# Merge and feed-forward weights stored and loaded by column chunks

## What was changed

On the host, the five matrices are laid out so that each group of 128 output columns is one block of 128 rows, with all of the contraction chunks for those columns side by side in a row. GpSimd loads the merge's three matrices in four chunks of 1, 1, 2 and 4 column groups, and the feed-forward's gate and up matrices in seven chunks of 1, 1, 2, 3, 4, 5 and 6; each chunk has its own semaphore, which all matrices of the chunk increase. TensorE waits for a chunk's semaphore where it first uses the chunk. A load's rows are 2,048 elements for the gate matrix (as before), 1,024 instead of 2,048 for glu, 256 instead of 1,024 for attention, and 1,024 instead of 2,816 for feed-forward gate and up. The bytes, the matmuls and their order are the same. The output weights of the merge and the down weights are loaded as before.

```diff
@@ -37,6 +37,9 @@
     return out
 
 
+
+DCHUNKS = ((0, 1), (1, 2), (2, 4), (4, 8))
+FCHUNKS = ((0, 1), (1, 2), (2, 4), (4, 7), (7, 11), (11, 16), (16, 22))
 BLOCKS = attention_blocks()
 NBLK = len(BLOCKS)
 
@@ -79,11 +82,11 @@
     wqkv = din("wqkv", [3, D, 768])
     wu = din("wu", [D, 512])
     wgate = din("wgate", [D, 2048])
-    wglu = din("wglu", [512, 2048])
-    wao = din("wao", [256, D])
+    wglu = din("wglu", [D, 1024])
+    wao = din("wao", [D, 256])
     wout = din("wout", [D, D])
-    wfg = din("wfg", [D, DFF])
-    wfu = din("wfu", [D, DFF])
+    wfg = din("wfg", [DFF, D])
+    wfu = din("wfu", [DFF, D])
     wfd = din("wfd", [DFF, D])
     gains = din("gains", [3, D])
     a_re = din("a_re", [32, 64])
@@ -239,11 +242,11 @@
 
     md_ = Arena(nc, mix.at)
     wgt = md_.take("wgt", [128, 8 * 2048], BF16)
-    WG3 = wgt[:].rearrange("p (k c) -> p k c", k=8)
+    WG5 = wgt[:].rearrange("p (d k i c) -> p d k i c", d=8, k=8, i=2)
     wgl = md_.take("wgl", [128, 4 * 2048], BF16)
-    WL3 = wgl[:].rearrange("p (k c) -> p k c", k=4)
+    WL5 = wgl[:].rearrange("p (d k i c) -> p d k i c", d=8, k=4, i=2)
     waos = md_.take("waos", [128, 2 * D], BF16)
-    WA3 = waos[:].rearrange("p (k c) -> p k c", k=2)
+    WA4 = waos[:].rearrange("p (d k c) -> p d k c", d=8, k=2)
     wos = md_.take("wos", [128, 8 * D], BF16)
     WO3 = wos[:].rearrange("p (k c) -> p k c", k=8)
     mrg = md_.take("mrg", [128, 8 * 512], BF16)
@@ -259,8 +262,8 @@
     wgs = ff.take("wgs", [128, 8 * DFF], BF16)
     wus2 = ff.take("wus2", [128, 8 * DFF], BF16)
     wds = ff.take("wds", [128, NFC * D], BF16)
-    WGF = wgs[:].rearrange("p (k c) -> p k c", k=8)
-    WUF = wus2[:].rearrange("p (k c) -> p k c", k=8)
+    WGF = wgs[:].rearrange("p (n k c) -> p n k c", n=NFC, k=8)
+    WUF = wus2[:].rearrange("p (n k c) -> p n k c", n=NFC, k=8)
     WDF = wds[:].rearrange("p (k c) -> p k c", k=NFC)
     xf = [ff.take(f"xf{i}", [128, D], F32) for i in range(2)]
     xr = [ff.take(f"xr{i}", [128, D], F32) for i in range(2)]
@@ -1032,11 +1035,10 @@
 
     def pool_merge(p, q):
         after_ssm(p, q)
-        for i in range(2):
-            p.dma_start(out=WG3[:, i * 4:(i + 1) * 4, :],
-                        in_=wgate[i * 512:(i + 1) * 512].rearrange("(k p) c -> p k c", p=128)).then_inc(sem("w_gate"), 16)
-        p.dma_start(out=WL3, in_=wglu.rearrange("(k p) c -> p k c", p=128)).then_inc(sem("w_glu"), 16)
-        p.dma_start(out=WA3, in_=wao.rearrange("(k p) c -> p k c", p=128)).then_inc(sem("w_ao"), 16)
+        for i, (lo, hi) in enumerate(DCHUNKS):
+            for (dst, src, w) in ((wgt, wgate, 2048), (wgl, wglu, 1024), (waos, wao, 256)):
+                p.dma_start(out=dst[:, lo * w:hi * w].rearrange("p (d c) -> p d c", c=w),
+                            in_=src[lo * 128:hi * 128, :].rearrange("(d p) c -> p d c", p=128)).then_inc(sem(f"w_d{i}"), 16)
         p.dma_start(out=WO3, in_=wout.rearrange("(k p) c -> p k c", p=128)).then_inc(sem("w_out"), 16)
 
     def pe_merge(pe, q):
@@ -1045,37 +1047,34 @@
             tsl = slice(tb * 512, (tb + 1) * 512)
             for dc in range(8):
                 n = q * 32 + tb * 8 + dc
-                c0 = slice(dc * 128, (dc + 1) * 128)
-                c1 = slice(1024 + dc * 128, 1024 + (dc + 1) * 128)
-                if tb == 0 and dc == 0:
-                    pe.wait_ge(sem("w_gate"), 32 * (q + 1))
+                if tb == 0:
+                    for i, (lo, _) in enumerate(DCHUNKS):
+                        if dc == lo:
+                            pe.wait_ge(sem(f"w_d{i}"), 48 * (q + 1))
                 if n:
                     pe.wait_ge(sem("d_sA"), n)
                 for kc in range(8):
-                    t = pe.matmul(banks[0][:, :], lhsT=WG3[:, kc, c0], rhs=H3[:, kc, tsl], start=kc == 0, stop=kc == 7)
+                    t = pe.matmul(banks[0][:, :], lhsT=WG5[:, dc, kc, 0, :], rhs=H3[:, kc, tsl], start=kc == 0, stop=kc == 7)
                 t.then_inc(sem("d_g0"), 1)
                 if n:
                     pe.wait_ge(sem("d_sB"), n)
                 for kc in range(8):
-                    t = pe.matmul(banks[1][:, :], lhsT=WG3[:, kc, c1], rhs=H3[:, kc, tsl], start=kc == 0, stop=kc == 7)
+                    t = pe.matmul(banks[1][:, :], lhsT=WG5[:, dc, kc, 1, :], rhs=H3[:, kc, tsl], start=kc == 0, stop=kc == 7)
                 t.then_inc(sem("d_g1"), 1)
-                if tb == 0 and dc == 0:
-                    pe.wait_ge(sem("w_ao"), 16 * (q + 1))
-                    pe.wait_ge(sem("w_glu"), 16 * (q + 1))
                 if n:
                     pe.wait_ge(sem("d_mA"), n)
                 for kc in range(2):
-                    t = pe.matmul(banks[2][:, :], lhsT=WA3[:, kc, c0], rhs=AT3[:, kc, tsl], start=kc == 0, stop=kc == 1)
+                    t = pe.matmul(banks[2][:, :], lhsT=WA4[:, dc, kc, :], rhs=AT3[:, kc, tsl], start=kc == 0, stop=kc == 1)
                 t.then_inc(sem("d_ao"), 1)
                 if n:
                     pe.wait_ge(sem("d_mE"), n)
                 for kc in range(4):
-                    t = pe.matmul(banks[3][:, :], lhsT=WL3[:, kc, c0], rhs=YA3[:, kc, tsl], start=kc == 0, stop=kc == 3)
+                    t = pe.matmul(banks[3][:, :], lhsT=WL5[:, dc, kc, 0, :], rhs=YA3[:, kc, tsl], start=kc == 0, stop=kc == 3)
                 t.then_inc(sem("d_za"), 1)
                 if n:
                     pe.wait_ge(sem("d_sE"), n)
                 for kc in range(4):
-                    t = pe.matmul(banks[4][:, :], lhsT=WL3[:, kc, c1], rhs=YA3[:, kc, tsl], start=kc == 0, stop=kc == 3)
+                    t = pe.matmul(banks[4][:, :], lhsT=WL5[:, dc, kc, 1, :], rhs=YA3[:, kc, tsl], start=kc == 0, stop=kc == 3)
                 t.then_inc(sem("d_zb"), 1)
             pe.wait_ge(sem("d_mrg"), q * 32 + tb * 8 + 8)
             if tb == 0:
@@ -1150,9 +1149,10 @@
 
     def pool_ff(p):
         after_merge(p, NSEQ - 1)
-        for kc in range(8):
-            p.dma_start(out=WGF[:, kc, :], in_=wfg[kc * 128:(kc + 1) * 128, :]).then_inc(sem("w_fg"), 16)
-            p.dma_start(out=WUF[:, kc, :], in_=wfu[kc * 128:(kc + 1) * 128, :]).then_inc(sem("w_fu"), 16)
+        for i, (lo, hi) in enumerate(FCHUNKS):
+            for (dst, src) in ((wgs, wfg), (wus2, wfu)):
+                p.dma_start(out=dst[:, lo * D:hi * D].rearrange("p (n c) -> p n c", c=D),
+                            in_=src[lo * 128:hi * 128, :].rearrange("(n p) c -> p n c", p=128)).then_inc(sem(f"w_f{i}"), 16)
         for c2 in range(0, NFC, 2):
             p.dma_start(out=WDF[:, c2:c2 + 2, :],
                         in_=wfd[c2 * 128:(c2 + 2) * 128, :].rearrange("(k p) c -> p k c", p=128)).then_inc(sem("w_fd"), 16)
@@ -1175,23 +1175,22 @@
         after_merge(pe, NSEQ - 1)
         for i in range(4):
             h2_T(i)
-        pe.wait_ge(sem("w_fg"), 16 * 8)
         for blk in range(NFB):
             pe.wait_ge(sem("f_h2"), 4 * (blk + 1))
             for c in range(NFC):
                 n = blk * NFC + c
-                cs = slice(c * 128, (c + 1) * 128)
+                for i, (lo, _) in enumerate(FCHUNKS):
+                    if n == lo:
+                        pe.wait_ge(sem(f"w_f{i}"), 32)
                 if n >= 2:
                     pe.wait_ge(sem("f_sg"), n - 1)
                 for kc in range(8):
-                    t = pe.matmul(banks[c % 2][:, :], lhsT=WGF[:, kc, cs], rhs=H2[:, kc, :], start=kc == 0, stop=kc == 7)
+                    t = pe.matmul(banks[c % 2][:, :], lhsT=WGF[:, c, kc, :], rhs=H2[:, kc, :], start=kc == 0, stop=kc == 7)
                 t.then_inc(sem("f_g"), 1)
-                if n == 0:
-                    pe.wait_ge(sem("w_fu"), 16 * 8)
                 if n >= 2:
                     pe.wait_ge(sem("f_act"), n - 1)
                 for kc in range(8):
-                    t = pe.matmul(banks[2 + c % 2][:, :], lhsT=WUF[:, kc, cs], rhs=H2[:, kc, :], start=kc == 0, stop=kc == 7)
+                    t = pe.matmul(banks[2 + c % 2][:, :], lhsT=WUF[:, c, kc, :], rhs=H2[:, kc, :], start=kc == 0, stop=kc == 7)
                 t.then_inc(sem("f_u"), 1)
             for i in range(4):
                 n = blk * 4 + i
@@ -1446,12 +1445,17 @@
         wq[gi] = w_in[:, np.concatenate(cols)]
     shared["wqkv"] = wq
     shared["wu"] = f(w_in[:, 2304:2816])
-    shared["wgate"] = f(w_in[:, 2816:4864])
-    shared["wglu"] = f(inputs["w_glu"])[0]
-    shared["wao"] = f(inputs["w_attn_out"])[0]
+
+    def by_columns(w, parts):
+        k, n = w.shape[0] // 128, w.shape[1] // (128 * parts)
+        return f(w.reshape(k, 128, parts, n, 128).transpose(3, 1, 0, 2, 4)).reshape(n * 128, k * parts * 128)
+
+    shared["wgate"] = by_columns(w_in[:, 2816:4864], 2)
+    shared["wglu"] = by_columns(f(inputs["w_glu"])[0], 2)
+    shared["wao"] = by_columns(f(inputs["w_attn_out"])[0], 1)
     shared["wout"] = f(inputs["w_out"])[0]
-    shared["wfg"] = f(inputs["w_ffn_gate"])[0]
-    shared["wfu"] = f(inputs["w_ffn_up"])[0]
```

(2 more changed lines are left out.)

## The computation

```python
    for layer in range(DEPTH):
        h = rmsnorm(x, norm_mix_g[layer])
        proj = h @ w_in[layer]
        ...
        gate = jax.nn.sigmoid(proj[..., QKV_W + SSM_W:].astype(jnp.float32)).reshape(B, S, 2, D)
        ...
        attn_d = attn @ w_attn_out[layer]
        ssm_out = s5_branch(...)   # gelu(y) @ w_glu = (za, zb); za * sigmoid(zb)
        merged = (gate[:, :, 0] * attn_d.astype(jnp.float32)
                  + gate[:, :, 1] * ssm_out.astype(jnp.float32)).astype(x.dtype)
        x = x + merged @ w_out[layer]
        h2 = rmsnorm(x, norm_ffn_g[layer])
        ff = (jax.nn.silu(h2 @ w_ffn_gate[layer]) * (h2 @ w_ffn_up[layer])) @ w_ffn_down[layer]
        x = x + ff
    return rmsnorm(x, norm_final_g)
```

## The kernel as it stood

| | before |
|---|---|
| time, median of 3 runs | 2926.08 us (2924.91 to 2929.81) |
| profiled execution: its time / span of its slowest core | 2926.12 us / 2924.6 us |
| spans of the 8 cores | 2889.0 to 2924.6 us |
| TensorE busy (share of the span) | 2016.1 us (69%) |
| VectorE / ScalarE / GpSimd busy | 1197.0 / 809.9 / 240.8 us |
| software DMA queue: packets, MB, share of 16 engines | 19408, 46.66, 9.5% |
| TensorE waiting for gate weights in the merge (2 times) | 79.3 us |
| TensorE waiting for attention weights in the merge (2 times) | 17.4 us |
| TensorE waiting for gate weights in the feed-forward (once) | 47.9 us |

### One profiled run, no edit

The page is one execution under the profiler, slowest core; times in us unless marked ns, Lnnn a source line. Parts: engine busy times, 40 slices in busy tenths (PEclk is TensorE's granted clock), DMA queues, the critical chain, the costliest instruction groups (busy, mean ns, idle before and its releaser), DMA issues.

```text
span 2924.6 us, 33679 instructions; the slowest of 8 cores (2889.0 to 2924.6 us)
## 1 busy us (share of the span) xinstructions
PE 2016.1 (69%) x11667; PEld 1059.9 (36%) x11667; DVE 1197.0 (41%) x1807; ACT 809.9 (28%) x1812; POOL 240.8 (8%) x187
## 2 busy tenths in 40 slices
PE   0202898142199964994412599908999999999998
PEld 0101566122044322673311244303444444444443
DVE  6673356456344433468166244401322322223222
ACT  1435444022012234542111121111332322323321
POOL 0000343011000001441011000020000000000000
PEclk9999999575599986997755799958999999999999
DMA  2055300311631125000331612295202112112011
GB/s 55 30 198 136 48 2 2 115 65 65 113 81 58 58 101 123 2 2 1 115 129 24 113 58 81 73 195 105 87 15 72 51 51 73 44 44 87 20 53 44
DMA packets 69204, 203.84 MB, mean 70 GB/s; under 512 B 15280, under 2 KB 23984, under 8 KB 65968
## 3 DMA queue, kind: packets, MB, share of 16 engines
q1 hardware_dynamic: 49632, 155.03, 15.4%
q0 software_dynamic: 19408, 46.66, 9.5%
HBM read 198.00 MB, written 50.33 MB: 85 GB/s over the span
## 4 chain that ended last, share of the span: by engine, by line
PE 61%; DVE 15%; DMA 9%; issue 6%; ACT 5%; POOL 3%; another core or an unknown queue 2%; DVEq 0%; SPq 0%; ACTq 0%; POOLq 0%
PE bank L1194 10%; PE bank L1187 10%; PE bank L1208 10%; PE bank L1055 4%; PE bank L1060 4%; PE bank L727 3%; PE bank L729 3%; PE bank L1089 3%; DMA waos<-wao 3%; PE bank L924 2%; PE bank L1078 2%; PE bank L1073 2%; DMA wus<-wu 2%; DVE acc L886 2%
## 5 line engine op out<-in xcount | busy, mean ns | idle before, releaser
L1187 PE MATMUL bank<-h2fm,wgs 128*128 128x512 bf16 x1408 | 334.3, 380 | 47.9 <-DMA wgs<-wfg 47.9
L1194 PE MATMUL bank<-h2fm,wus 128*128 128x512 bf16 x1408 | 334.2, 380 | 0.9 <-DMA wus<-wfu 0.9
L1304 DVE TENSOR_TENSOR actb<-sg,bank 128x512 bf16<-128x512 f32 x176 | 121.0, 687 | 469.2 <-PE bank L1194 460.9
L1208 PE MATMUL bank<-wds,actb 128*128 128x512 bf16 x1408 | 308.6, 379 | 5.3 <-DVE actb L1304 5.3
L1187 PEld LDWEIGHTS bank<-h2fm,wgs 128*128 128x128 bf16 x1408 | 138.1, 98 | 215.2 <-issue 50.3
L1252 ACT ACTIVATE sg<-bank 128x512 f32<-128x512 f32 x176 | 105.1, 597 | 400.6 <-PE bank L1187 379.4
L1194 PEld LDWEIGHTS bank<-h2fm,wus 128*128 128x128 bf16 x1408 | 138.0, 98 | 168.6 <-issue 3.4
L1208 PEld LDWEIGHTS bank<-wds,actb 128*128 128x128 bf16 x1408 | 136.3, 98 | 166.0 <-issue 6.7
L1055 PE MATMUL bank<-h_fm,wgt 128*128 128x512 bf16 x512 | 125.3, 389 | 79.3 <-DMA wgt<-wgate 79.3
L727 PE MATMUL bank<-wg,h_fm 128*128 128x384 bf16 x768 | 145.6, 334 | 39.0 <-DMA wg<-wqkv 39.0
L1089 PE MATMUL bank<-wos,mrg 128*128 128x512 bf16 x512 | 128.3, 416 | 36.1 <-DVE mrg L1122 27.6
(11 more groups left out here) (222 smaller groups left out, 3105.8 us busy)
## 6 DMA issues: line engine op xcount, KB each, us to landing
tab<-ssm_tab SPq DMA_DIRECT2D x48, 512.0 KB, 4.9
xst<-x SPq DMA_DIRECT2D x32, 512.0 KB, 3.5
xsd<-x SPq DMA_DIRECT2D x32, 512.0 KB, 5.1
x1buf<-x1s SPq DMA_DIRECT2D x32, 512.0 KB, 2.9
xf<-x1buf SPq DMA_DIRECT2D x32, 512.0 KB, 4.6
xr<-x1buf SPq DMA_DIRECT2D x32, 512.0 KB, 3.4
out<-xr SPq DMA_DIRECT2D x32, 512.0 KB, 2.6
ssm_tab<-tbo SPq DMA_DIRECT2D x12, 1024.0 KB, 4.2
```

Source lines behind the costliest of these rows:

```text
L1187: t = pe.matmul(banks[c % 2][:, :], lhsT=WGF[:, kc, cs], rhs=H2[:, kc, :], start=kc == 0, stop=kc == 7)
L1194: t = pe.matmul(banks[2 + c % 2][:, :], lhsT=WUF[:, kc, cs], rhs=H2[:, kc, :], start=kc == 0, stop=kc == 7)
L1208: t = pe.matmul(banks[4 + half][:, :], lhsT=AC3[:, c, i * 128:(i + 1) * 128], rhs=WDF[:, c, half * 512:(half + 1) * 512], start=c == 0, st ...
L1304: v.tensor_tensor(out=AC3[:, c, :], in0=sg[:], in1=banks[2 + c % 2][:, :], op=ALU.mult).then_inc(sem("f_act"), 1)
```

## Timing with the edit

Faster: a run takes 2.6% less time than it did.

The changed kernel takes 2851.15 us (median of 4 runs, 2848.94 to 2852.51), the kernel before 2927.94 us (2924.91 to 2932.49): a ratio of 0.9736, 95% interval 0.9719 to 0.9753, or 76.8 us less. The profiled execution took 2848.94 us, with a span of 2847.4 us on its slowest core, core 0. The two cores of a pair (0 and 1, 2 and 3, and so on) run level in none of the six traces: counted from each core's own start, one issues its feed-forward loads 15.6 to 27.1 us after the other, and which one lags changes from run to run.

What follows compares the result with a forecast made beforehand. The prediction took TensorE's waits for whole weight matrices, in the merge and feed-forward, as the bound. Gains of 44 us (22 us twice) and 46 us sum to 90 us, giving 2836 us, range 2815 to 2858.

Steps and rivals of the forecast that it cites:

- The mechanism: Merge and feed-forward: TensorE stands still until a whole weight matrix has landed; waits of 44.64, 41.43 and 47.62 us.
- The split into 44 us for the two merges and 46 us for the feed-forward: Whole kernel: the merge gains about 22 us twice, the feed-forward 46 us, summing to 90 us.
- 22 us, twice: Merge loop: in the second sequence it ends near 1669 instead of 1691 us; about 22 us gained in each sequence.
- 26 us for the four groups of columns left: Merge, after the last landing: four groups of 26 matmuls, at 47.8 us for 192 matmuls, take 26 us.
- The last chunk of four groups as the limit of the merge: Merge: groups 4 to 7 land with the last bytes, near 1643 us; groups 0 to 3 can run ahead.
- The feed-forward, 46 us: Feed-forward: the loop moves from 2063.6 to about 2016 us, and 46 us remain after the down weights.
- stays behind the loads: Feed-forward: 22 chunks cost TensorE 76 us, loading about 78 us; activations are ready with about a third of the weights landed.
- at most a few of these 47 us back: Feed-forward: the down weights land near 2015 us and take back at most a few of the 47 us.
- Narrow rows were to cost little: Weight loads: smaller packets cost little, since down weights in rows of 1,024 elements already run at about 211 GB/s.
- a software queue priced by the packet: Feed-forward loads: 5,632 instead of 2,048 packets stretch 78 us to some 210, time about 3000 us; chance of slower 0.03.

## Review

### Why the prediction was nearly right, and where its sum was too large

The forecast was 2836 us, 90 us less than before, in a range of 2815 to 2858; measured were 2851.15 us, 76.8 us less. Of the two cores of a pair one always ran some 16 to 27 us behind the other; "lagging cores" are these four.

**The mechanism held, and it is the main cause of the result: TensorE works while the rest of the weights is still landing.** With the same layout, chunks and order of loads, but TensorE waiting for all chunks before its first matmul, the kernel took 2938.9 us, 10 us more than the kernel before it. So nothing of the gain is due to faster transfers of the weights: TensorE at work under the loads is worth 88 us against that kernel. Some 10 of these 88 us the kernel before had already, by the traces, since it made its first gate products ahead of the last landing; the rest is the gain, less what later landings take back.

**The split into 44 us for the two merges and 46 us for the feed-forward.** With the merge alone changed the kernel took 2891.75 us, 37 us less than before; by difference the feed-forward brings 40 us. In the traces the two merge loops became 17.2 and 16.2 us shorter on the lagging cores, and the way from the feed-forward's first weight load to its first down product went from 159.7 to 117.7 us, 42 us. The merge is thus the term that was mis-sized most, 33 us by the traces and 37 us by the run instead of 44.

**The merge, "22 us, twice".** Two steps of this term failed. First, it let the last chunk land when the last weights had landed before. It landed later: 48.1 us after the state space instead of 46.2 in the first merge, and 45.8 instead of 43.4 in the second (mean of 8 cores). It did so too where TensorE waited for all chunks (48.2 and 45.8 us), so TensorE's early start isn't the cause. With gate, glu and attention weights side by side in rows of 3,328 elements, and 4 loads instead of 12, the landing came back to 46.5 and 44.8 us, so narrow rows and more loads are most of the delay in the first merge; what is left in the second stays open. Second, it took 26 us for the four groups of columns left, from a mean over a long stretch (192 matmuls in 47.8 us). In the second merge they took 28.7 us on core 0, because the mean had spread over more than seven groups what these four pay in full: TensorE had stood still for 6.7 us, and the first group ran at a mean granted clock of 0.69 and took 8.4 us instead of 5.6; and the wait for the vector chain behind the last group is 3.5 us for four groups as it was for eight.

**The last chunk of four groups as the limit of the merge.** That was right: with eight chunks of one group in place of four chunks the kernel took 2824.7 us, 26 us less, and each merge loop some 14 us less.

**The feed-forward, 46 us.** The loop was to move forward by the full wait of 47 us, since TensorE "stays behind the loads", and the down weights, landing when they had before, were to take "at most a few of these 47 us back". The first held: in the changed kernel TensorE waited for no gate or up chunk in the first block for longer than 2 us, and on core 0 it was busy for 78.9 of the 79.3 us of the 22 chunks. It even started sooner than forecast, with its activations ready 25.0 us after the first load was issued (mean of 8 cores) instead of 30.3 before; with all chunks waited for it was 25.2 us, so this comes with the layout. It brought no time, because the down weights set the end. The second came out too small: the down weights landed 117.6 us after the first load instead of 112.7, and TensorE waited 10.9 to 16.1 us for them, depending on the core. The bound moved from the gate and up weights to the whole of the 17.3 MB, which a TensorE that starts early can't shorten and even lengthens: by reaching the next block's norm sooner it calls two loads of 512 KB of activations into the same window. Where TensorE waited for all chunks and those loads came later, the down weights landed at 113.7 us, though the rows were as narrow; with those loads, but gate and up weights side by side in rows of 2,048 elements, they landed at 115.6 us. So 3 to 4 of the 5 us go with the activations and 1 to 2 us with the rows.

**Narrow rows were to cost little, since the down weights, in rows of 1,024 elements, ran at 211 GB/s.** The conclusion was about right, 1 to 2 us a stage, and the reading behind it was wrong: the rise to 211 GB/s at the end of the window goes with the neighbouring core and not with the rows. In the trace of before it begins at about 1992 us on core 3, when core 2, the other core of the pair, has its last down weights (1993 us, each counted from its own start); in the three other pairs too the lagging core's rate rises to 211 GB/s within 2 us of the leading core's last landing. The last number of each line is GB/s, first core 3 with both cores loading and then alone, then core 2 with down weights only and both loading:

```profile
1956.00:1991.00 35.00, 8.07 (x22) 2.76 (x23) 0.69 (x1) 1.88 (x2) 0.00 (x0) 0.52 1.03 168
1993.00:2014.00 21.00, 21.00 (x99) 9.51 (x97) 4.13 (x6) 3.58 (x6) 0.00 (x0) 1.00 1.12 210
```

```profile
1972.00:1992.00 20.00, 19.89 (x92) 9.11 (x93) 3.50 (x6) 3.58 (x6) 0.00 (x0) 1.00 0.98 150
```

The same rows of 1,024 elements thus went at 150 GB/s beside a neighbour that loaded and at 210 GB/s without. The Trainium skill, HBM Reference, section Specifications (TRN2), says that the two NeuronCores of a domain share its bandwidth, about 358 GB/s for each, and that a core alone measures about 425. These loads read two bytes for each byte counted here, so 168 and 150 GB/s written are 336 and 300 GB/s read, somewhat under that share, and 210 GB/s written are 420 GB/s read by a core alone; the trace agrees with the page.

**The rival, a software queue priced by the packet (about 3000 us)**, is refuted: the gate and up weights of the feed-forward went from 2,048 to 5,632 packets and landed 82.2 us after the first load instead of 80.9, 1.3 us later and not 130 us.

### What to carry to other kernels

When an engine waits for a whole matrix, split the load in the order of use and let it wait chunk by chunk; size the chunks so that little work is left behind the last landing, for that rest is what the split doesn't hide. In the sum, take the work left at the clock it will really run at after a standstill, and ask what loads the faster engine will call into the same window. Before a rate in a trace is put down to row size, look at whether the neighbouring core was loading at that time. And let a control that takes the early start away wait just where the old kernel waited: here it waited for more, and the larger part of what it took over the old kernel came from that and not from the layout.

### What the runs showed of the hardware

Narrow rows of weights let the other queue through. Five loads of activations of 512 KB, issued on the hardware queue, had a median of 15.1 us to landing among weight rows of 2,816 elements and one of 9.4 us among rows of 1,024 (first core 3 before, then core 4 of the changed kernel with TensorE waiting for all chunks before its first matmul; both are lagging cores, and in neither does TensorE run early):

```profile
xf<-x1buf SPq DMA_DIRECT2D x5, 512.0 KB, 15.1
```

```profile
xf<-x1buf SPq DMA_DIRECT2D x5, 512.0 KB, 9.4
```

Of the loads issued 20 to 25 us after the first weight load, the first took 20.2 us on core 3 before, 16.2 us among rows of 2,048 elements (core 4 of the changed kernel with gate and up weights side by side) and 9.3 us among rows of 1,024 (core 0 of the changed kernel). The Trainium skill, DMA: Bandwidth & Descriptors, section Queues, rings and completion order, says that each DMA engine goes round the queues that have work for it, a whole packet at a time, a packet being a run of descriptors.
